# Low-rank products on scaled weights, a first query by units of 128 tokens, and key factors placed ahead of the centred rows

## The chip, the cores and the metric
The kernel runs on one core of a Trainium2 chip. The metric is the device time of one execution in microseconds (us). The core has a TensorE (PE, with its weight loads as PEld), a VectorE (DVE), a ScalarE (ACT), a GpSimd (POOL) and a SyncE (SP) that issues most plain transfers; all transfers share 16 DMA engines.

## What is computed
One inference step of a two-layer trunk over 512 prompt tokens and 64 sample tokens of width 1024. Layer 0 mixes with RWKV-7, layer 1 with a Conformer convolution; behind each comes a PEER channel mixer that fetches expert rows. The parts that matter here:

```
xx = xprev - x                               # token shift
xm = x + xx * mu[i]                          # six mixed inputs: r, k, v, w, a, g
r, k, v = xm[0..2] @ w_rkv
w = -softplus(-(w0 + tanh(xm[3] @ w1) @ w2)) - 0.5 ;  decay = exp(-exp(w))
a = sigmoid(a0 + (xm[4] @ a1) @ a2) ;  g = sigmoid(xm[5] @ g1) @ g2
kk = k*k_k / |k*k_k| ;  kf = k * (1 + (a-1)*k_a)
S = S*w + (S @ -kk)(kk*a)' + v kf' ;  y = S @ r          # per head, over tokens
yn = (y - mean(y)) * rsqrt(var(y) + eps) * ln_w + ln_b    # per head
out = ((yn + sum(r*kf*r_k) * v) * g) @ w_o
# PEER: q = xb @ w_q ; s = q . sub_keys ; two top-16 lists -> 16 experts a head
# act = gelu(u_tab[idx] . xb) ; out = sum(gate * act * v_tab[idx])
```

Everything is float32.

## The kernel before
The activations lie feature-major: eight chunks (C = 8) of 128 features by 576 tokens (N), in two halves of 288 columns for TensorE. Three parts follow one another.

**Front of the mixer** (`wkv`, after `rmsnorm`). On DVE `neighbours` writes the steps xx into K.x (L788 to L792, 35.5 us on the clock of the profile). Then `mix` (L796, 128x576) makes mixed inputs chunk by chunk: for the decay's and the rate's low-rank products into the four buffers `tmp`, two chunks in flight, and for the key into `xm[1]`; then receptance, value and, later, gate. On TensorE `first_front` takes the chunks in the same order: for each chunk the two low-rank products (L396, each with 64 output columns, each for two halves of the tokens) and the key product (L383, in `mixed`), then receptance, with the decay and rate products (`decay_and_rate`, L375 and L376) between, the norm sums (L371), value and gate. ACT applies tanh (L685) to the hidden rows, then copies and sigmoids (L640, L641). DVE takes up again with `logs` (L802) when the last decay sigmoid is there.

**Eight pairs of heads** (loop `for i in range(C)`). Each engine's list for pair i ends with work for pair n = i + 1. On DVE it ends: reciprocals (L823), `unit_key` (L832), `bonus_terms` (L836), the centred rows `yc` (L941), then `make_factors(n)` (L842 to L848: five products and a small memset that signals `factors`). On TensorE: head sums for the mean (L617), what is left of the next pair's projections, the gate product (L445), a wait for ACT's squares of yc, the variance sums (L625), and at the head of the next pair the bonus sums (L487) and then, after a wait for `factors`, the Gram products (L453 on). On ACT: `value`, the squares (L772), the gate copy (L705), the root of the variance (L778). These orders are written out by hand:

```
pe.wait_ge(act_s.sem, act_s.value(f"ysq.{i}"))   # then var.i on TensorE
...                                              # next pair: bonus.n
pe.wait_ge(dve_s.sem, dve_s.value(f"factors.{i}"))
small_gram(i, "L", at, bt, ...)
```

**Retrieval and convolution** (`retrieval_and_conv`). The prompt's first 256 tokens (half A: units 0 and 1 of 128 tokens) go first. After the norm n0A, TensorE forms query 0: `query(0, 0)` and `query(0, 1)` (L1296), each eight products of 256 columns into the same PSUM bank 7, so that the second waits for ACT's copy (L1616) of the first, then `score` (L1305) for both units, copied by ACT (L1627). DVE's `choose(0)` (L1847 to L1883) ranks keys and writes the expert indices of unit 0; then POOL issues the gathers (L1276), each of 128 rows of 8 KB, into a ring of 11 buffers. A gather into a used buffer waits until TensorE's `combine_row` (L1334) has taken the row. DVE's `dot` (L1922) reads a row as it lands. Background work (samples, output products, the convolution) is laid beside the 1152 rows by row counts. Query 1 needs the next query weights, whose load SP issues when query 0's scores are done.

Of the kernel before, what the change touches and what calls it, by code (L numbers as in the profile page):

```python
# [16 lines left out]
ALU = mybir.AluOpType  # L17
# [3 lines left out]
P = 128  # L21
D = 1024
C = D // P
# [163 lines left out]
def wkv(nc, K, I, normed, low_in, xm, y_out, hid_wa, hid_g, R, xm_at, wo_done, x_back, low2, prm, low_loaded, prm_loaded, wl):  # L187
# [45 lines left out]
    tmp = [[M.cut(N) for _ in range(2)] for _ in range(2)]  # L233
# [4 lines left out]
    mix_dve = Steps(K.sem("mix_dve"), [f"{x}{k}" for k in range(C) for x in ("rate", "key")]  # L238
                    + [f"{x}{k}" for x in ("receptance", "value", "gate") for k in range(C)])
    mix_pe = Steps(K.sem("mix_pe"), [f"hidden{k}" for k in range(C)] + ["key", "receptance", "value", "gate"])  # L240
    mix_act = Steps(K.sem("mix_act"), ["rate", "gate"])
# [84 lines left out]
    with nc.Block() as block:  # L326
# [35 lines left out]
        def _(pe):  # L362
# [24 lines left out]
            def first_front():  # L387

                pe.wait_ge(low_in, 32)
                for j in range(3):  # L390
                    pe.wait_ge(wl[j], 16)
                for k in range(C):
                    pe.wait_ge(mix_dve.sem, mix_dve.value(f"rate{k}"))
                    for s in range(2):
                        for j in range(2):
                            last = pe.matmul(ps[of_head(j), s, 0:HALF], low[:, k, of_head(j)], tmp[k % 2][j][:, of_half(s)],  # L396
                                             start=k == 0, stop=k == C - 1)
                    last.then_inc(mix_pe.at(f"hidden{k}"), 1)
                    mixed("key", K.w[0], xm[1], 4, k)
# [236 lines left out]
        def _(act):  # L636
# [47 lines left out]
            act.wait_ge(mix_pe.sem, mix_pe.value(f"hidden{C - 1}"))  # L684
# [96 lines left out]
        def _(dve):  # L781
            tt, ts, stt = dve.tensor_tensor, dve.tensor_scalar, dve.scalar_tensor_tensor

            def neighbours():
# [6 lines left out]
                for c in range(C):  # L791
                    tt(xs[:, c, :, 1:ST], hs[:, c, :, 0:ST - 1], hs[:, c, :, 1:ST], ALU.subtract)  # L792
# [45 lines left out]
            def make_factors(n):  # L838
# [6 lines left out]
                tt(rt, r_s, e_pos, ALU.mult)  # L845
                dve.drain()
                tt(bt, ba, e_neg, ALU.mult)
                dve.memset(sc_state[0], 0.0).then_inc(dve_s.at(f"factors.{n}"), 1)  # L848
# [1517 lines left out]
```

## Time and profile before
| | us |
|---|---|
| runs | 3717.39, 3720.38, 3723.23 (median 3720.38) |
| the profiled execution | 3720.96, span 3719.2 |
| PE, DVE, ACT, POOL busy | 2813.9, 2674.9, 1453.8, 1433.9 |
| gathers: first issue, last row's dot | 623.25, 3700.54 |

The front runs from 0 to 86 us, the eight pairs to 585 us, the first norm and query to 623 us, and the gathers with all that lies beside them to the end. Times in the rows are microseconds from the start of the span; a timeline row is start, length, engine, line, operation, shapes and count, and in brackets the idle time ahead of it with what ended it. A float32 product leaves two MATMUL records, so "x32" on TensorE is 16 products.

### The profile page before, as it was taken

How to read it: one execution, taken by the hardware profiler on the slowest of the kernel's cores; microseconds unless marked ns; L12 is line 12 of the kernel's file. 1: busy time of each engine (PE TensorE's matmuls, PEld its weight loads, DVE VectorE, ACT ScalarE, POOL GpSimd, SP SyncE). 2: the span in 40 equal slices, each digit the busy share in tenths (PEclk: the TensorE clock that was granted, in tenths of full speed). 3: DMA queues.
4: the chain of work that ended last, by engine and by line, in shares of the span. 5: the costliest groups of instructions: out<-in, count | busy, mean ns of one | idle time of the engine just before them, and what ended most of it. 6: DMA issues, size and time to landing. Idle time of an engine off the chain costs nothing.

```text
span 3719.2 us, 56236 instructions
## 1 busy us (share of the span) xinstructions
PE 2813.9 (76%) x20324; PEld 1333.2 (36%) x20324; DVE 2674.9 (72%) x6281; ACT 1453.8 (39%) x4371; POOL 1433.9 (39%) x1305
## 2 busy tenths in 40 slices
PE   7999996777787578787787768887886666666655
PEld 4777774323332124343332223443331222222111
DVE  7454644888676677877877778998676777777775
ACT  3434432333343344444444334444443333333333
POOL 0111111444444444434444444334454444444442
PEclk9999997888897779988798779999896877887878
DMA  2010114999999999999999999999999999999997
GB/s 91 21 40 21 40 47 161 425 426 425 426 426 427 426 427 416 382 414 421 411 420 427 427 426 425 400 374 384 396 419 426 426 426 427 426 427 426 427 426 311
DMA packets 198279, 1312.95 MB, mean 353 GB/s; under 512 B 25968, under 2 KB 34288, under 8 KB 44272
## 3 DMA queue, kind: packets, MB, share of 16 engines
q0 software_dynamic: 165888, 1208.03, 77.6%
q1 hardware_dynamic: 32112, 101.33, 7.0%
q8 instruction: 159, 2.61, 0.3%
q14 instruction: 120, 0.98, 0.1%
HBM read 1303.42 MB, written 5.86 MB: 352 GB/s over the span
## 4 chain that ended last, share of the span: by engine, by line
DMA 34%; DVE 21%; PE 19%; ACT 4%; issue 3%; DVEq 2%; POOL 1%; ACTq 1%; SPq 0%; POOLq 0%
DMA arena<-in_uv,arena 34%; DVE arena L1922 10%; PE psum L1334 8%; PE psum L1296 4%; PE psum L1494 3%; PE psum L1524 2%; DVE arena L2111 2%; ACT wbuf L1665 1%; DVE arena L1850 1%; ACT arena L1660 1%; POOL arena L1276 1%; DVE arena L2085 1%; DVE arena L1847 1%; DVE arena L1854 1%; ACT arena L1656 1%
## 5 line engine op out<-in xcount | busy, mean ns | idle before, releaser
L1334 PE MATMUL psum<-arena,wbuf 64*64 64x512 f32 (+1 forms) x8704 | 1455.5, 739 | 803.4 <-ACT wbuf L1665 797.5
L1276 POOL DMA_INDIRECT arena<-in_uv,arena x1152 | 1359.4, 1180 | 1737.6 <-PE psum L1334 1559.4
L1922 DVE SCALAR_TENSOR_TENSOR arena<-arena 128x1024 f32<-128x1024 f32 x1152 | 1392.3, 1222 | 480.5 <-DMA arena<-in_uv,arena 453.1
L1334 PEld LDWEIGHTS psum<-arena,wbuf 64*64 64x64 f32 (+1 forms) x8704 | 335.1, 153 | 1674.4 <-ACT wbuf L1665 1304.2
L1656 ACT ACTIVATE arena<-arena 128x2 f32<-128x2 f32 x576 | 117.0, 203 | 1663.3 <-DVE arena L1922 1644.0
L1665 ACT ACTIVATE wbuf<-cst,arena 128x64 f32<-128x64 f32 x1152 | 338.2, 340 | 40.8 <-issue 1.4
L1296 PE MATMUL psum<-arena,wbuf 128*128 128x256 f32 (+1 forms) x1024 | 311.8, 453 | 9.7 <-DVE arena L1933 5.8
L1660 ACT ACTIVATE arena<-arena 128x1 f32<-128x1 f32 x1152 | 276.7, 287 | 41.8 <-issue 2.4
L1296 PEld LDWEIGHTS psum<-arena,wbuf 128*128 128x128 f32 x1024 | 202.8, 208 | 170.5 <-issue 129.2
L365 PE MATMUL psum<-arena,wbuf 128*128 128x288 f32 x672 | 189.5, 414 | 0.0
L2111 DVE SCALAR_TENSOR_TENSOR arena<-arena,par 128x256 f32<-128x256 f32 x240 | 115.7, 482 | 48.3 <-ACT arena L1763 42.6
L1656 ACT ACT_TABLE_LOAD x107 | 137.3, 1283 | 19.3 <-DVE arena L1922 17.0
L1514 PE MATMUL psum<-arena 128*128 128x256 f32 (+1 forms) x512 | 137.0, 415 | 0.0
L962 POOL COPY arena<-arena 64x256 f32<-64x256 f32 x8 | 3.2, 397 | 331.6 <-DVE x L848 331.6
L365 PEld LDWEIGHTS psum<-arena,wbuf 128*128 128x128 f32 x672 | 117.9, 190 | 26.8 <-issue 2.7
L1494 PE MATMUL psum<-arena 128*128 128x320 f32 (+1 forms) x384 | 113.2, 439 | 16.7 <-ACT arena L1775 16.3
L1524 PE MATMUL psum<-arena 64*64 64x256 f32 x1024 | 123.3, 392 | 0.0
L1514 PEld LDWEIGHTS psum<-arena 128*128 128x128 f32 x512 | 93.6, 190 | 57.9 <-issue 36.8
L913 DVE SCALAR_TENSOR_TENSOR x<-psum,arena,cst 128x128 f32<-128x128 f32 x32 | 11.2, 350 | 138.4 <-PE psum L585 138.4
L1646 ACT ACT_TABLE_LOAD x79 | 101.4, 1283 | 4.9 <-issue 1.0
L1494 PEld LDWEIGHTS psum<-arena 128*128 128x128 f32 x384 | 72.0, 196 | 71.2 <-issue 34.7
L1922 DVE DVE_READ_ACCUMULATOR arena<-arena 128x1 f32 x1152 | 94.7, 82 | 0.0
(311 smaller groups left out, 3121.7 us busy)
## 6 DMA issues: line engine op xcount, KB each, us to landing
wbuf<-in_w_q SPq DMA_DIRECT2D x32, 1152.0 KB
arena<-in_uv,arena POOLq DMA_INDIRECT x1152
arena<-in_w_pw SPq DMA_DIRECT2D x16, 1024.0 KB
wbuf<-in_w_rkv SPq DMA_DIRECT2D x24, 512.0 KB, 4.4
arena<-in_w_o SPq DMA_DIRECT2D x16, 512.0 KB, 7.3
arena<-in_w_pw SPq DMA_DIRECT2D x16, 512.0 KB
x<-in_x SPq DMA_DIRECT2D x4, 576.0 KB, 7.3
arena<-in_state SPq DMA_DIRECT2D x8, 256.0 KB
```

The costliest lines, as they stand in the source:

```text
L365: last = pe.matmul(ps[:, bank, 0:HALF], K.w[j][:, k, :], src[:, k, of_half(h)], start=k == 0, stop=k == C - 1)
L1276: pool.indirect_dma_start(ring[:, g % RING, :], None, I["uv"][p // 2], bass.IndirectOffsetOnAxis(ap=idx[:, s % 4, j:j + 1], axis=0)).then_ ...
L1296: last = pe.matmul(ps[:, 7, 0:WIDTH[half]], K.w9[j][:, k, :], h[half][:, k, :], start=k == 0, stop=k == C - 1)
L1334: last = pe.matmul(ps[e * HD:(e + 1) * HD, 2 * (u % 2) + a if u < NB else 4, :], diag[t, g % DIAGS, :], ring[t, g % RING, D + e * 512:D + ...
L1494: last = pe.matmul(ps[:, BANK[c % 2], 0:WIDTH[half]], weights[c % 2][:, k, :], src[:, k, :], start=k == 0, stop=k == C - 1)
L1514: last = pe.matmul(out, wb[j][:, k, :], h[half][:, k, :], start=k == 0, stop=k == C - 1)
L1524: last = pe.matmul(part[q], tap_diags[q, k, :], ups[c % 2][q, k:k + 2 * P], start=k == 0, stop=k == PE_TAPS - 1)
L1656: act.activation(gelu[:, q], dots[:, q], ACT.Gelu)
L1660: act.activation(coef[:, c:c + 1], gelu[:, c:c + 1], ACT.Copy, scale=share[:, s % 4, j + k:j + k + 1])
L1665: act.activation(diag[:, (g + k) % DIAGS, :], K.ident2, ACT.Copy, scale=coef[:, c:c + 1]).then_inc(diag_ready, 1)
L1922: stt(out=row, in0=row, scalar=1.0, in1=tok[p % 2][:, UNITS[p % 2].index(u), :], op0=ALU.mult, op1=ALU.mult, accum_out=dots[:, g % COLS:g ...
L2111: last = stt(out=out, in0=up[:, k:k + 2 * P], scalar=K.par[:, TAP0 + k, c:c + 1], in1=out, op0=ALU.mult, op1=ALU.add)
```

## The change
It has three parts.

1. Front: the low-rank products are formed as x @ W + xx @ (mu * W). ACT writes `low_mu`, sixteen scaled copies of 128x64. TensorE runs eight chunks of the unscaled weights on the normed rows and eight chunks of the scaled ones on the steps, each chunk as two products of 128 output columns (decay and rate side by side), all before the key product. The sixteen mixes for them, `tmp`, and DVE's waits for `hidden` go.
2. Query 0: by units of 128 tokens, each of the four parts in its own PSUM bank, and the scores of unit 0 between the parts of unit 1. The ranking of unit 0 waits for its own scores only.
3. Pairs: `make_factors` is split. The three products that depend on the key (ba, kt, bt) run ahead of yc, the other two (at, rt) and the signal behind it.

```diff
             def first_front():
                 pe.wait_ge(low_in, 32)
+                for weights, rows in ((low, normed), (low_mu, xx)):
+                    if rows is xx:
+                        pe.wait_ge(mix_dve.sem, mix_dve.value("steps"))
+                        pe.wait_ge(mix_act.sem, mix_act.value("scaled"))
+                    for k in range(C):
+                        for s in range(2):
+                            last = pe.matmul(ps[:, s, 0:HALF], weights[:, k, 0:P], rows[:, k, of_half(s)],
+                                             start=rows is normed and k == 0, stop=rows is xx and k == C - 1)
+                last.then_inc(mix_pe.at("hidden"), 1)
                 for j in range(3):
                     pe.wait_ge(wl[j], 16)
                 for k in range(C):
-                    pe.wait_ge(mix_dve.sem, mix_dve.value(f"rate{k}"))
-                    for s in range(2):
-                        for j in range(2):
-                            last = pe.matmul(ps[of_head(j), s, 0:HALF], low[:, k, of_head(j)], tmp[k % 2][j][:, of_half(s)],
-                                             start=k == 0, stop=k == C - 1)
-                    last.then_inc(mix_pe.at(f"hidden{k}"), 1)
                     mixed("key", K.w[0], xm[1], 4, k)
...
+            act.wait_ge(low_in, 32)
+            for k in range(C):
+                for j in range(2):
+                    last = act.activation(low_mu[:, k, of_head(j)], low[:, k, of_head(j)], ACT.Copy,
+                                          scale=K.par[:, MU0 + 3 + j, k:k + 1])
+            last.then_inc(mix_act.at("scaled"), 1)
...
-            def make_factors(n):
+            def key_factors(n):
                 dve.wait_ge(act_s.sem, act_s.value(f"exps.{n}"))
                 if n:
                     dve.wait_ge(pool_s.sem, pool_s.value(f"s_copies.{n - 1}"))
-                stt(out=at, in0=kk, scalar=-1.0, in1=e_prev, op0=ALU.mult, op1=ALU.mult)
                 tt(ba, kk, av, ALU.mult)
                 tt(kt, kf, e_neg, ALU.mult)
+                dve.drain()
+                tt(bt, ba, e_neg, ALU.mult)
+
+            def make_factors(n):
+                stt(out=at, in0=kk, scalar=-1.0, in1=e_prev, op0=ALU.mult, op1=ALU.mult)
                 tt(rt, r_s, e_pos, ALU.mult)
-                dve.drain()
-                tt(bt, ba, e_neg, ALU.mult)
                 dve.memset(sc_state[0], 0.0).then_inc(dve_s.at(f"factors.{n}"), 1)
...
             for k in range(C):
-                if k >= 2:
-                    dve.wait_ge(mix_pe.sem, mix_pe.value(f"hidden{k - 2}"))
-                mix(3, tmp[k % 2][0], k)
-                mix(4, tmp[k % 2][1], k).then_inc(mix_dve.at(f"rate{k}"), 1)
                 mix(1, xm[1][:, k, :], k).then_inc(mix_dve.at(f"key{k}"), 1)
...
                     bonus_terms(n)
+                    dve.drain()
+                    key_factors(n)
                 dve.wait_ge(pe_s.sem, pe_s.value(f"mean.{i}"))
                 stt(out=in_two(yc[i]), in0=ps[:, 0:2, 0:T // 2], scalar=-1.0 / HD, in1=in_two(y_s),
                     op0=ALU.mult, op1=ALU.add).then_inc(dve_s.at(f"yc.{i}"), 1)
                 if more:
-                    dve.drain()
                     make_factors(n)
...
+            def first_query():
+
+                def part(name, u, j):
+                    for k in range(C):
+                        last = pe.matmul(ps[:, 2 * u + j, 0:P], K.w9[j][:, k, :], h[0][:, k, u * P:(u + 1) * P],
+                                         start=k == 0, stop=k == C - 1)
+                    last.then_inc(ask_pe.at(f"{name}{j}_0"), 1)
...
+                part("q", 0, 0)
+                part("q", 0, 1)
+                part("r", 1, 0)
+                scores("s0", 0, "q1_0")
+                part("r", 1, 1)
+                scores("t0", 1, "r1_0")
...
-            for row in range(15):
-                ask(0, row)
+            first_query()
...
-                    dve.wait_ge(ask_act.sem, ask_act.value(f"{'s' if u < NB else 't'}{q}"))
+                    dve.wait_ge(ask_act.sem, ask_act.value(f"{'s' if u < NB and (q or u == 0) else 't'}{q}"))
```

ACT's copies follow the same order as `first_query`. The next query weights are loaded when the last scores ("t0") are done.

## Rows read from the trace of the kernel before

**Rows 1.** Windows of 50 us: length, busy and count by engine, granted clock, DMA share, GB/s
```profile
650.00:700.00 50.00, 37.38 (x274) 16.95 (x270) 43.55 (x102) 16.83 (x59) 23.02 (x20) 0.88 1.01 426
...
2400.00:2450.00 50.00, 45.56 (x275) 22.08 (x276) 46.47 (x102) 21.97 (x70) 19.06 (x16) 0.90 0.88 340
```
**Rows 2.** Timeline of the front, 29 to 87 us, DVE and TensorE
```profile
29.74 4.42 DVE L788 TENSOR_TENSOR x<-arena 128x4088 f32<-128x4088 f32 x1 [0.32 <-PEq L125]
35.51 24.66 DVE L796 SCALAR_TENSOR_TENSOR arena<-x,par,arena 128x576 f32<-128x576 f32 x33
...
37.21 2.19 PE L396 MATMUL psum<-arena 128*64 128x288 f32 x8 [18.43 <-DVE arena L796]
...
59.90 0.51 PE L375 MATMUL psum<-arena 64*128 64x288 f32 x1
...
65.26 1.35 DVE L802 TENSOR_TENSOR_SCAN arena<-cst,arena 128x576 f32<-128x576 f32 x1
...
75.21 7.92 PE L383 MATMUL psum<-arena 128*128 128x288 f32 x32
...
84.95 1.14 PE L487 MATMUL psum<-arena,cst 128*128 128x288 f32 x4
...
86.02 1.63 PE L453 MATMUL psum<-arena 64*64 64x64 f32 x80
```
**Rows 3.** Windows of 1 us, TensorE alone: busy and count, granted clock, DMA share
```profile
29.00:30.00 1.00, 0.00 (x0) 0.50 0.00 0
...
40.00:41.00 1.00, 1.00 (x6) 0.90 0.00 0
...
606.00:607.00 1.00, 1.00 (x4) 0.60 0.00 0
```
**Rows 4.** Timeline between pairs 0 and 1, DVE, ACT and TensorE
```profile
140.94 0.81 DVE L836 SCALAR_TENSOR_TENSOR arena<-arena 128x576 f32<-128x576 f32 x1
141.67 0.68 DVE L941 SCALAR_TENSOR_TENSOR x<-psum,x 128x512 f32<-128x512 f32 x1
142.52 0.76 DVE L842 SCALAR_TENSOR_TENSOR arena<-arena 128x576 f32<-128x576 f32 x1 [0.17 <-issue]
...
146.09 0.17 DVE L848 MEMSET x<- 128x128 f32 x1
...
142.53 0.62 ACT L772 ACTIVATE x<-x 128x512 f32<-128x512 f32 x1
...
143.20 1.13 PE L625 MATMUL psum<-x,cst 128*128 128x256 f32 x4
144.17 1.14 PE L487 MATMUL psum<-arena,cst 128*128 128x288 f32 x4
146.31 1.63 PE L453 MATMUL psum<-arena 64*64 64x64 f32 x80 [1.01 <-DVE x L848]
```
**Rows 5.** Who waited for DVE's memset L848, us in all and times
```profile
  PE psum L453: 7.0, 7
```
**Rows 6.** Timeline of the first query, its ranking and the first gather
```profile
600.93 6.59 PE L1296 MATMUL psum<-arena,wbuf 128*128 128x256 f32 x16 [5.78 <-DVE arena L1933]
...
607.56 0.38 ACT L1616 ACTIVATE arena<-psum 128x256 f32<-128x256 f32 x1 [11.89 <-PE psum L1296]
608.09 3.69 PE L1296 MATMUL psum<-arena,wbuf 128*128 128x256 f32 x16 [0.57 <-ACT arena L1616]
...
612.25 1.16 PE L1305 MATMUL psum<-wbuf,arena 128*128 128x128 f32 x8 [0.47 <-ACT arena L1616]
...
614.08 0.49 DVE L1847 MAX8 arena<-arena 128x8 f32<-128x128 f32 x2 [9.61 <-ACT arena L1627]
...
618.48 3.72 PE L1296 MATMUL psum<-arena,wbuf 128*128 128x256 f32 x16 [2.75 <-DMA wbuf<-in_w_q]
...
623.25 1.15 POOL L1276 DMA_INDIRECT arena<-in_uv,arena  x1 [38.58 <-DVE arena L1883]
...
632.04 1.22 DVE L1922 SCALAR_TENSOR_TENSOR arena<-arena 128x1024 f32<-128x1024 f32 x1
```

More of the change, by code:

```diff
@@ L232, in wkv @@
     M = Region(K.arena, tmp_at)
-    tmp = [[M.cut(N) for _ in range(2)] for _ in range(2)]
+    low_mu = M.cut(C, P)
     assert M.at <= l_at + 4 * NB * HD and K.low_at >= g_at
@@ L237, in wkv @@
     rows_ready, shift_stored = K.sem("mix_rows_ready"), K.sem("mix_stored")
[L238 to L241, printed above, removed]
+    mix_dve = Steps(K.sem("mix_dve"), ["steps"] + [f"{x}{k}" for x in ("key", "receptance", "value", "gate") for k in range(C)])
+    mix_pe = Steps(K.sem("mix_pe"), ["hidden", "key", "receptance", "value", "gate"])
+    mix_act = Steps(K.sem("mix_act"), ["scaled", "rate", "gate"])
     p_stored, zeroed = (K.sem(f"wkv_{x}") for x in ("p_stored", "zeroed"))
@@ L683, in _ @@
             act.drain().then_inc(rows_ready, 1)
-            act.wait_ge(mix_pe.sem, mix_pe.value(f"hidden{C - 1}"))
+            act.wait_ge(mix_pe.sem, mix_pe.value("hidden"))
             act.activation(halves(hid_wa[0:64, :]), of_banks(ps, 0, slice(0, 64)), ACT.Tanh)
@@ L791, in neighbours @@
                 for c in range(C):
-                    tt(xs[:, c, :, 1:ST], hs[:, c, :, 0:ST - 1], hs[:, c, :, 1:ST], ALU.subtract)
+                    last = tt(xs[:, c, :, 1:ST], hs[:, c, :, 0:ST - 1], hs[:, c, :, 1:ST], ALU.subtract)
+                last.then_inc(mix_dve.at("steps"), 1)
                 dve.drain()
@@ L1078, in retrieval_and_conv @@
                                      K.sem("conv_stored"), K.sem("y_stored"))
[L1079 removed]
+    by_unit = ["q0_0", "q1_0", "r0_0", "s0", "r1_0", "t0"]
+    asked = by_unit + [f"{x}{q}" for q, (p, _) in enumerate(PASSES) if q
+                       for x in (("q0_", "q1_", "s") if p % 2 == 0 else ("q0_", "q1_", "s", "t"))]
     ask_pe, ask_act = Steps(K.sem("ask_pe"), asked), Steps(K.sem("ask_act"), asked)
[L1081 removed]
+    over_asked = lambda q: f"{'s' if q and PASSES[q][0] % 2 == 0 else 't'}{q}"
     each = lambda n, x: [f"{n}.{x}{c}" for c in range(C)]
@@ L1298, in query, with scores @@
                     last.then_inc(ask_pe.at(f"q{j}_{q}"), 1)
+            def first_query():
[4 more added lines that the diff above has]
+                    last.then_inc(ask_pe.at(f"{name}{j}_0"), 1)
+                def scores(name, u, query):
+                    pe.wait_ge(ask_act.sem, ask_act.value(query))
+                    for j in range(2):
+                        last = pe.matmul(ps[:, (7, 4)[u], j * NKEYS:(j + 1) * NKEYS], q_sb[:, j, u * P:(u + 1) * P], K.w9[j][:, C, :], start=True, stop=True)
+                    last.then_inc(ask_pe.at(name), 1)
+                pe.wait_ge(wq_loaded, 16)
+                pe.wait_ge(dve_b.sem, dve_b.value(f"{last_out[0]}.out{C - 1}"))
+                part("q", 0, 0)
[4 more added lines that the diff above has]
+                scores("t0", 1, "r1_0")
             def score(q, name, local):
@@ L1619, in take_query, with take_first_query, part, scores @@
                 last.then_inc(ask_act.at(f"q{j}_{q}"), 1)
+            def take_first_query():
+                def part(name, u, j):
+                    act.wait_ge(ask_pe.sem, ask_pe.value(f"{name}{j}_0"))
+                    act.activation(q_sb[:, j, u * P:(u + 1) * P], ps[:, 2 * u + j, 0:P],
+                                   ACT.Copy).then_inc(ask_act.at(f"{name}{j}_0"), 1)
+                def scores(name, u):
+                    act.wait_ge(ask_pe.sem, ask_pe.value(name))
+                    act.activation(s_sb[:, u, :], ps[:, (7, 4)[u], 0:2 * NKEYS], ACT.Copy).then_inc(ask_act.at(name), 1)
+                part("q", 0, 0)
+                part("q", 0, 1)
+                part("r", 1, 0)
+                scores("s0", 0)
+                part("r", 1, 1)
+                scores("t0", 1)
             def take_scores(q, name, u, n):
@@ L1800, in _ @@
                 pass
-            for row in range(18):
-                ask(0, row)
+            take_first_query()
             for _ in to_tokens("k0A", 0, 0, "n0A"):
```

5 lines of the change are left out of this document (2 added, 3 removed).

## The prediction
> **What bounds the kernel now.** I read from the end backwards. The windows show transfers filling all 16 DMA engines from soon after the first gather (share 1.01 at 426 GB/s), with gaps only in a few stretches of the convolutions, where the share falls to 0.88 [rows 1]. A gather is 128 rows of 8 KB, 1.05 MB, so at 426 GB/s it takes 2.46 us, and 1152 of them 2837 us of the 3096 us behind the first issue at 623.25 [rows 1, 6]. The retrieval is bound by transfers; what lies ahead of its first gather is paid in full, and none of the three edits touches anything behind it except through the time at which it starts. So the question is only when that first gather is issued. Ahead of it stand three stretches, one for each part of the change: the front, read from its timeline [rows 2], the turn from one pair of heads to the next, seven times [rows 4, 5], and the first query [rows 6].
>
> **Part 1, the front.** DVE runs the mixes without a gap from 35.51: 33 of them in 24.66 us, 0.747 us each [rows 2]. Sixteen go, 12.0 us of DVE time; value mixes now end at 35.5 + 24 x 0.747 = 53.4. But DVE next needs the decay sigmoids, whose product is on TensorE at 59.90 and again behind three more chunks, and takes up only at 65.26 [rows 2]. So TensorE becomes what is late, and its own list must be added up. It can start at 29.74 (DVE's first instruction of the same block), on the normed rows, which need no steps. Its work up to the first decay product is 32 low-rank products of 128 columns instead of 32 half-wide ones, 16 key products and 6 receptance products: 54 products, 108 records. A record of 288 columns takes 7.92 / 32 = 0.2475 us [rows 2]; that is 26.7 us. The granted clock at that point is 0.50, the lower of its two levels (1.2 instead of 2.4 GHz) [rows 3]. Before, it rose at about 40.2, 3.0 us after the first product at 37.21 [rows 2, 3]; behind the pause at 600.93 it rose at about 606.8, after 5.9 us [rows 3, 6]. Half of such a time is lost: 1.5 to 2.9 us; I take 1.9, nearer to the first since that is the same stretch. First decay product: 29.74 + 26.7 + 1.9 = 58.3 against 59.90, so **-1.6 us**, between -0.5 and -2.4. Covers: the steps are there at 35.5 and wanted at about 39.5; ACT's sixteen scaled copies, at no more than the 0.38 us of its 128x256 copy [rows 6], take at most 6.1 us from 29.7, so 35.8, also before 39.5; without that cover each us late would be a us lost. From the first decay product to the Gram products TensorE has no wait of note, so the shift is kept to 86.02.
>
> **Part 2, the first query.** From TensorE's start at 600.93 to DVE's ranking at 614.08 are 13.15 us: 6.59 for the first 16 records (the lower clock), a copy by ACT (0.38) in which TensorE stands still, 3.69, another copy, scores, and a copy of both units' scores [rows 6]. After the change 48 records of 128 columns and 4 of scores stand ahead of unit 0's ranking, and the copies of the queries hide beside TensorE's next part. A record of 128 columns costs half of one of 256: 0.206 us at the low clock (6.59 / 16 / 2), 0.115 at the high one (3.69 / 16 / 2); the score records, which have 128 columns, took 1.16 / 8 = 0.145 with their tail, which is the upper bound [rows 6]. With the clock rising after 3.0 us: 14.6 records, then 37.4 x 0.115, together 7.3 us; after 5.9 us: 8.6 us; between them 7.95. On top come 0.2 of tail, a 128x256 copy of 0.38 and two handovers of about 0.05: 8.6 us. The gain is 13.15 - 8.65 = 4.5; with the upper bound of a record and the late clock 10.0 us, a gain of 3.1; at best 5.2. I take **-4.4 us**. The nine us of ranking (614.08 to 623.25) stay. What is moved past something here is the load of the next query weights: it waits for unit 1's scores, now some 1.5 us earlier than before (68 + 4 records and one more ACT copy), so the second query, which waited 2.75 us for these weights, and the softmax behind it come only 1.5 to 2.5 us earlier, and so does the first dot (632.04) [rows 6]. That does not cost the gain: eleven gathers, 27 us of transfers, can be outstanding before the first combined row is needed, and that row comes within about 10 us of the first dot; the DMA engines don't run dry.
>
> The Trainium skill ("TensorE: Matmul & The Clock Gate", Part 1) says that the low clock is the resting state and that activity releases it. The trace agrees, 0.50 after pauses and a rise within 3.0 and 5.9 us of work [rows 3, 6]. By it, more and shorter products after a pause change nothing as long as they are back to back; had the clock stayed low throughout the new query, 52 x 0.206 + 0.7 = 11.4 us, its gain would be 1.7 us.
>
> **Part 3, the turn between pairs.** DVE is not waiting there: bonus 140.94, yc 141.67, the five factor products from 142.52 and the memset at 146.09 follow one another [rows 4]. The split only exchanges order. Same instructions, same two drains: `factors` comes when it did, within 0.1 us, and nothing is gained on DVE. yc, though, now stands behind three products. The five products with their drain take 146.09 - 142.52 = 3.57, so 0.71 each, three 2.14; the bonus ends 0.81 after its start, the drain with its waits costs 0.17: yc starts 3.12 after the bonus product instead of 0.73, **2.4 us later** [rows 4]. Behind yc are queued: ACT's squares (142.53), then its gate copy and root; TensorE's variance sums (143.20), and behind these on the same engine the next pair's bonus sums (144.17) and the Gram products [rows 4]. The Gram products follow the bonus sums by 1.07 us when nothing else is late (84.95 to 86.02) [rows 2]. So they could have begun at 145.24 and began at 146.31: a slack of 1.07, seen as 1.01 us of idle [rows 4], and in all seven turns (7.0 us, 7 times) [rows 5]. New start: 144.17 + 2.39 + 1.07 = 147.63, **+1.3 us a turn**; if the 0.18 us between yc and the squares was ACT still at work and shrinks to 0.08, +1.2. Everything after the Gram products hangs on them in a chain. Seven turns: 7 x 1.25 = **+8.8 us**, bounds 8.0 and 9.5. The root of the variance comes 2.4 us later too and has room: DVE's normalisation that reads it stands behind the next pair's first level of products.
>
> **Sum.** -1.6 - 4.4 + 8.8 = +2.8 us on the profiled execution's own time of 3720.96: 3723.8. The median of the runs is 3720.38, 0.6 below it, so 3723.2. About 0.2% (7.4 us) is what a measurement of this kernel can tell from no change.
>
> **The rivals.**
> - *The wait at the turn is hidden* (the bonus sums, or what the Gram products wait for, have more slack than I see, so part 3 costs nothing). Then 3720.4 - 6.0 = 3714.4. Against it speaks that the idle in front of the Gram products is 1.0 us in every turn and the delay 2.4 [rows 4, 5]. Chance 0.14, for a small further gain that takes it under 3713 some 0.1.
> - *The whole 2.4 us is paid at each turn*: `factors` comes late by as much as the slack, because the two last products stand behind yc and its wait and pay both the drain and the handover from the mean again. From 1.07 us of such lateness on, the slack is gone: 7 x 2.4 = 16.8, so 3720.4 - 6.0 + 16.8 = 3731.2, slower than before. For it: a gap of 0.17 appears in front of L842 already [rows 4], and nothing excludes more gaps of the kind. Against it: the head sums for the mean are long done. Chance 0.12.
> - *The gathers gain only what the dots gain*, some 2 us in place of 4.4, or the front gains nothing. 3725.6, and 3727.2 with both. For it: the first dot is led by the softmax, not by the transfers. Against it: the DMA share of 1.01 in what follows [rows 1]. Chance 0.12.
> - *TensorE's clock falls in the wider gap at the turn.* The gap grows from 1.0 to about 2.4 us. Each fall would cost some 2 us, so 3723.2 + 14 = 3737. A pause of 2.75 us before the second query left the clock up [rows 6]. Chance 0.03.
> - *Noise behind the first gather*: the background work meets other gaps of the transfers in the convolutions [rows 1], a few us either way. Chance 0.09.
>
> **How the numbers follow.** The forecast, 3723.2 with its own bounds 3720 to 3727, has 0.50. The range that leaves 2 in 10 out reaches from the hidden turn, 3714, to just under the fully paid one, 3730. Faster by over 0.2% means under 3713: a part of the first rival and of the noise, 0.12. Slower by over 0.2% means over 3727.8: the second and fourth rival and the upper tails of the others, 0.25. The rest, 0.63, is within 0.2%.
>
> **What would show it.** In the profile after: the first decay product at about 58.3; the Gram products of pair 0 at about 84.4; the distance from one pair's Gram products to the next's up by 1.25 us, with TensorE's idle before the variance sums and released by ACT's squares, and none released by the memset; yc 3.1 us after the bonus product; ranking 8.6 us after the query's start; the first gather at 623.25 - 1.6 + 8.8 - 4.4 = 626.0. I am wrong if the pairs keep their distance, if the low-rank products wait for ACT or run past 48 us, or if the end doesn't move with the first gather.

## The result and the profile after

| | before | after |
|---|---|---|
| median of 20 runs each, taken in turn on one chip | 3722.01 | 3726.20 |
| lowest and highest | 3717.39, 3724.74 | 3716.73, 3732.63 |
| the profiled execution, its span | 3720.96, 3719.2 | 3726.45, 3724.7 |
| PE, DVE, ACT, POOL busy | 2813.9, 2674.9, 1453.8, 1433.9 | 2793.7, 2663.5, 1458.7, 1416.3 |
| first gather issued | 623.25 | 625.42 |

The ratio of after to before, estimated from all the runs, is 1.0014, with a 95% interval of 1.0007 to 1.0020: +5.2 us, between +2.6 and +7.4 (the two medians differ by 4.2). That is slower by a small amount, and within 0.2% of no change. The forecast was 3723.2 us with a range from 3714 to 3730; the measured 3726.2 lies in the range, 3.0 us above the forecast. Of these 3.0 us, 1.6 are the kernel before itself: the forecast was built on a median of 3720.38, and over 20 runs it was 3722.01.

**The front after** (timeline of DVE, ACT and TensorE; columns as in [rows 2]):

```profile
29.10 3.93 ACT L686 ACTIVATE arena<-arena,par 128x64 f32<-128x64 f32 x16 [10.16 <-PEq L125]
29.12 4.42 DVE L796 TENSOR_TENSOR x<-arena 128x4088 f32<-128x4088 f32 x1 [0.32 <-PEq L125]
29.12 9.60 PE L395 MATMUL psum<-arena 128*128 128x288 f32 x32 [10.96 <-PEq L125]
...
34.91 17.59 DVE L805 SCALAR_TENSOR_TENSOR arena<-x,par,arena 128x576 f32<-128x576 f32 x24
38.56 7.92 PE L395 MATMUL psum<-x,arena 128*128 128x288 f32 x32
46.32 10.88 PE L382 MATMUL psum<-arena,wbuf 128*128 128x288 f32 x44
...
57.13 0.51 PE L374 MATMUL psum<-arena 64*128 64x288 f32 x1
...
62.27 1.36 DVE L811 TENSOR_TENSOR_SCAN arena<-cst,arena 128x576 f32<-128x576 f32 x1 [9.69 <-ACT arena L642]
...
82.19 1.13 PE L489 MATMUL psum<-arena,cst 128*128 128x288 f32 x4
...
83.25 1.63 PE L455 MATMUL psum<-arena 64*64 64x64 f32 x80
```

This block began at 29.12, 0.62 us earlier than in the profile of before. So I compare distances from its start. The decay product stands 28.01 us behind it (before 30.16), the Gram products 54.13 (before 56.28): 2.15 us earlier, without a wait between the low-rank products and the key product. From the decay product to the Gram products it is 26.12 us in both. DVE's 9.69 us of idle ahead of the scan is where the sixteen mixes went.

**The turn between pairs 0 and 1 after** (timeline of DVE, ACT and TensorE, to be laid beside [rows 4]):

```profile
138.46 0.81 DVE L845 SCALAR_TENSOR_TENSOR arena<-arena 128x576 f32<-128x576 f32 x1
139.43 0.76 DVE L851 TENSOR_TENSOR arena<-arena 128x576 f32<-128x576 f32 x1 [0.16 <-issue]
...
140.94 0.76 DVE L854 TENSOR_TENSOR arena<-arena 128x576 f32<-128x576 f32 x1
141.61 0.68 DVE L951 SCALAR_TENSOR_TENSOR x<-psum,x 128x512 f32<-128x512 f32 x1
142.22 0.75 DVE L857 SCALAR_TENSOR_TENSOR arena<-arena 128x576 f32<-128x576 f32 x1
142.33 0.63 ACT L780 ACTIVATE x<-x 128x512 f32<-128x512 f32 x1 [2.18 <-DVE x L951]
...
143.01 1.13 PE L627 MATMUL psum<-x,cst 128*128 128x256 f32 x4 [2.34 <-ACT x L780]
143.61 0.17 DVE L859 MEMSET x<- 128x128 f32 x1
143.98 1.14 PE L489 MATMUL psum<-arena,cst 128*128 128x288 f32 x4
...
145.05 1.63 PE L455 MATMUL psum<-arena 64*64 64x64 f32 x80
```

The centred rows (L951) start 3.15 us behind the bonus product (L845), ACT waits 2.18 us for them, TensorE waits 2.34 us for ACT's squares. The Gram products follow the bonus sums by 1.07 us: the memset had started 1.44 us before them, at 143.61. It comes 5.15 us behind the bonus product, as before (140.94 to 146.09), so the factors are not late. Over all turns, the waits between 83 and 585 us (who waited for whom: us in all, times, the longest) show the same; TensorE's wait for the memset, 7.0 us in seven turns before [rows 5], has left the list.

```profile
PE psum L627 <- ACT x L780: 16.3, 7, 2.3
```

The distance from one pair's Gram products to the next's was 60.31 us in the undisturbed turns before and is 61.53 now. One turn is dearer, and for another reason: between pairs 2 and 3 the granted clock falls (timeline of TensorE, then windows of 1 us: length, busy and count, granted clock, DMA share, GB/s):

```profile
266.58 1.13 PE L627 MATMUL psum<-x,cst 128*128 128x256 f32 x4 [2.33 <-ACT x L780]
...
267.55 1.78 PE L489 MATMUL psum<-arena,cst 128*128 128x288 f32 x4
...
269.26 2.53 PE L455 MATMUL psum<-arena 64*64 64x64 f32 x80
```

```profile
266.00:267.00 1.00, 0.42 (x2) 1.00 0.79 275
267.00:268.00 1.00, 1.00 (x6) 0.94 0.15 36
268.00:269.00 1.00, 1.00 (x3) 0.50 0.00 0
...
270.00:271.00 1.00, 1.00 (x39) 0.50 0.00 0
271.00:272.00 1.00, 1.00 (x40) 0.85 0.00 0
```

The wait is the same 2.33 us as in the other turns. The clock is still at 2.4 GHz when TensorE takes up again and drops to 1.2 GHz over a microsecond later. The bonus sums take 1.78 instead of 1.14 us and the Gram products 2.53 instead of 1.63; the distances on both sides of these Gram products are 62.47 and 63.24 instead of 61.53, 2.65 us more together.

**The first query after** (timeline of DVE, ACT, TensorE and GpSimd, beside [rows 6]):

```profile
606.55 8.50 PE L1315 MATMUL psum<-arena,wbuf 128*128 128x128 f32 x48 [5.78 <-DVE arena L1983]
...
614.88 0.61 PE L1322 MATMUL psum<-wbuf,arena 128*128 128x128 f32 x4
...
615.53 0.39 ACT L1663 ACTIVATE arena<-psum 128x256 f32<-128x256 f32 x1 [0.17 <-PE psum L1322]
615.95 0.49 DVE L1897 MAX8 arena<-arena 128x8 f32<-128x128 f32 x2 [5.86 <-ACT arena L1663]
...
624.23 6.41 PE L1307 MATMUL psum<-arena,wbuf 128*128 128x256 f32 x16 [3.60 <-DMA wbuf<-in_w_q]
...
625.42 1.15 POOL L1287 DMA_INDIRECT arena<-in_uv,arena  x1 [35.34 <-DVE arena L1933]
...
639.42 1.22 DVE L1972 SCALAR_TENSOR_TENSOR arena<-arena 128x1024 f32<-128x1024 f32 x1
```

Ranking starts 9.40 us behind the query's start (13.15 before), the first gather 9.47 behind that (9.17). These 0.3 us go with part 1: the distance is 9.47 to 9.49 us in all nine profiles of kernels with it and 9.16 or 9.17 in all five without (in e1, of the next section, DVE pauses 0.29 us ahead of one of the index searches, with nothing in the profile that it waits for). The second query waits 3.60 us for its weights, and here the clock falls in the wait, at 622.9: 6.41 us instead of 3.72. So the first dot comes 14.0 us behind the first gather instead of 8.8.

### The profile page after: what moved, and what is told of

Its sections match the earlier page's. It is cut to its first block, busy times and chain, and to the rows that moved or that the text cites. A ratio compares the mean times of both kernels' runs of the same rounds, so it can differ in the third digit from the quotient of the medians.

```text
span 3724.7 us, 56303 instructions
## 1 busy us (share of the span) xinstructions
PE 2793.7 (75%) x20356; PEld 1337.5 (36%) x20356; DVE 2663.5 (72%) x6265; ACT 1458.7 (39%) x4390; POOL 1416.3 (38%) x1305
## 4 chain that ended last, share of the span: by engine, by line
DMA 36%; DVE 21%; PE 17%; ACT 4%; issue 3%; DVEq 2%; POOL 1%; ACTq 1%; SPq 0%; POOLq 0%
DMA arena<-in_uv,arena 35%; DVE arena L1972 10%; PE psum L1368 7%; PE psum L1307 3%; PE psum L1528 2%; DVE arena L2161 2%; PE psum L1558 2%; POOL arena L1287 1%; ACT wbuf L1716 1%; DVE arena L1900 1%; DVE arena L2135 1%; ACT arena L1711 1%; DVE arena L1897 1%; DVE arena L1904 1%; ACT arena L1707 1%
## 5 line engine op out<-in xcount | busy, mean ns | idle before, releaser
L1368 PE MATMUL psum<-arena,wbuf 64*64 64x512 f32 (+1 forms) x8704 | 1439.5, 731 | 828.6 <-ACT wbuf L1716 827.7
L1287 POOL DMA_INDIRECT arena<-in_uv,arena x1152 | 1341.6, 1165 | 1752.4 <-PE psum L1368 1584.1
L1307 PE MATMUL psum<-arena,wbuf 128*128 128x320 f32 (+1 forms) x992 | 297.8, 447 | 4.2 <-DMA wbuf<-in_w_q 3.6
L1307 PEld LDWEIGHTS psum<-arena,wbuf 128*128 128x128 f32 x992 | 193.1, 205 | 162.0 <-issue 118.1
L2161 DVE SCALAR_TENSOR_TENSOR arena<-arena,par 128x256 f32<-128x256 f32 x240 | 115.8, 482 | 48.1 <-ACT arena L1814 41.9
L1707 ACT ACT_TABLE_LOAD x107 | 137.3, 1283 | 19.3 <-DVE arena L1972 17.6
L364 PEld LDWEIGHTS psum<-arena,wbuf 128*128 128x128 f32 x672 | 117.9, 190 | 26.8 <-issue 2.7
L1972 DVE DVE_READ_ACCUMULATOR arena<-arena 128x1 f32 x1152 | 94.8, 82 | 0.0
```

What stands on the lines that cost most here:

```text
L364: last = pe.matmul(ps[:, bank, 0:HALF], K.w[j][:, k, :], src[:, k, of_half(h)], start=k == 0, stop=k == C - 1)
L1287: pool.indirect_dma_start(ring[:, g % RING, :], None, I["uv"][p // 2], bass.IndirectOffsetOnAxis(ap=idx[:, s % 4, j:j + 1], axis=0)).then_ ...
L1307: last = pe.matmul(ps[:, 7, 0:WIDTH[half]], K.w9[j][:, k, :], h[half][:, k, :], start=k == 0, stop=k == C - 1)
L1368: last = pe.matmul(ps[e * HD:(e + 1) * HD, 2 * (u % 2) + a if u < NB else 4, :], diag[t, g % DIAGS, :], ring[t, g % RING, D + e * 512:D + ...
L1707: act.activation(gelu[:, q], dots[:, q], ACT.Gelu)
L1972: stt(out=row, in0=row, scalar=1.0, in1=tok[p % 2][:, UNITS[p % 2].index(u), :], op0=ALU.mult, op1=ALU.mult, accum_out=dots[:, g % COLS:g ...
```

## The experiments

Each time is compared with runs of the kernel before on the same chip, taken between; a column "us" gives the recorded ratio's distance from 1 in microseconds. "Pairs" is the time from the Gram products of pair 0 to those of pair 7, which holds the seven turns; it was 423.83 us before and is 433.87 after. All of it comes from the timelines.

### One part alone, and two of the three

e1_front_only is the changed kernel with the old factors and the old query:

```diff
-                    dve.drain()
-                    key_factors(n)
                 dve.wait_ge(pe_s.sem, pe_s.value(f"mean.{i}"))
...
-            first_query()
+            for row in range(15):
+                ask(0, row)
```

> Only part 1 of the change (low-rank products on scaled weights); pairs and first query as before. My theory (TensorE's list bounds the front): Gram products of pair 0 start some 2.2 us earlier after the same start of the block, pairs 60.3 us apart as before, first gather 2 us earlier, time 2 us under before. Rival (the front's gain is taken back at a later wait): pair 0 earlier, first gather not.

e2_query_only is the kernel before with `first_query`, its score copies and the wait of `choose` from the change:

```diff
-            for row in range(15):
-                ask(0, row)
+            first_query()
```

> Only part 2 (first query by units). My theory: ranking starts 9.4 us after the query's first product in place of 13.2, the first gather 3.8 us earlier; the second query starts later than a ranking earlier would let it, with TensorE's clock down after the wait for its weights, so the first dot is not earlier but some 1 to 2 us later than before. If the end follows the gathers the time is 3.8 us under before; if it follows the first dot, 0 to 2 us above before.

e3_factors_only is the kernel before with the split:

```diff
                     bonus_terms(n)
+                    dve.drain()
+                    key_factors(n)
                 dve.wait_ge(pe_s.sem, pe_s.value(f"mean.{i}"))
...
                 if more:
-                    dve.drain()
                     make_factors(n)
```

> Only part 3 (key factors ahead of the centred rows). My theory: pairs 61.5 us apart in place of 60.3, seven times, so 8.5 us over before, first gather 8.5 us later; TensorE waits some 2.3 us for ACT's squares at every turn, and where its clock falls in such a wait a turn costs one more us. Rival (the turn is hidden, and the second query is what costs): pairs 60.3 us apart and no change of the time.

e4_front_and_query is the changed kernel without the split.

> Parts 1 and 2 without part 3. My theory: 8.5 to 10 us under the changed kernel, so 4 to 6 us under before, pairs 60.3 us apart. If the end follows the first dot, it is about 0 to 1 us under before and the changed kernel's excess is only partly that of the pairs.

e12_front_again and e13_factors_again are e1 and e3 once more, on another occasion.

> The kernel with part 1 alone once more, since its first timing (1.0003, 0.9994 to 1.0012) does not tell 2 us from none. My theory: Gram products of pair 0 start 54.2 us behind the start of the block in place of 56.3 to 57.7, and the time is 2 to 3 us under before. Rival (the gain is lost behind the first gather): the same 54.2, and no difference of the time again.

> The kernel with part 3 alone once more, on the same chip as the run of part 1. My theory: 7 x 1.2 = 8.5 us for the order and 1 to 3 us for each time that TensorE's clock falls in the wait at a turn, of which there were two of seven in the first profile: 10 to 15 us over before, and every turn above 61.9 us in the profile is one with such a fall or a single stall. If the part costs 8.5 alone, 8 to 9 us over.

| kernel | median | ratio to before, 95% | us | pairs | Gram of pair 0 behind the block's start | ranking behind the query's start | first gather |
|---|---|---|---|---|---|---|---|
| e1, part 1 | 3721.57 | 1.0003 (0.9994, 1.0012) | +1.1 | 423.41 | 54.26 | 13.28 | 620.12 |
| e12, part 1 | 3721.02 | 1.0002 (0.9993, 1.0010) | +0.7 | 423.38 | 54.52 | 13.31 | 621.18 |
| e2, part 2 | 3714.29 | 0.9987 (0.9978, 0.9996) | -4.8 | 425.42 | 57.69 | 9.27 | 619.28 |
| e3, part 3 | 3736.25 | 1.0046 (1.0032, 1.0060) | +17.1 | 436.64 | 57.73 | 13.22 | 636.84 |
| e13, part 3 | 3738.39 | 1.0045 (1.0032, 1.0058) | +16.7 | 440.06 | 57.69 | 13.26 | 642.67 |
| e4, parts 1 and 2 | 3716.82 | 0.9986 (0.9977, 0.9995) | -5.2 | 423.10 | 54.69 | 9.39 | 617.91 |

Part 2 gives some 5 us, part 3 costs some 17 us alone and 10.4 us beside the other two (5.2 + 5.2, after against e4). Part 1 shortens the front in every profile (54.0 to 54.7 us from the block's start to the Gram products with it, 56.3 to 57.7 without), and the time of the kernel not measurably in two measurements. -1.6 lies within both intervals, so a small gain isn't excluded. But nothing points to one: both ratios are above 1, and e4, measured together with e2 and differing from it by part 1 alone, has the same ratio within 0.0001 and the higher median (3716.82 against 3714.29). e4 is the version to keep: its lead on the kernel before is 5.2 us, between 1.9 and 8.6.

Part 3 alone costs about twice the 8.8 us of the forecast. The pairs' own distances give a large part of the reason. In e3 the shortest turns take 61.51, as in the changed kernel; but there are two falls of the clock, like the one above, and the turns beside them take 3.8 and 2.3 us more. Of the 3.8 us, 1.28 are a stall in pair 1 that has nothing to do with the clock: the profiles of before and of e2 have it in the same turn, at the full clock (61.59 instead of 60.31). In e13 there are three falls, and the five turns beside them take 9.1 us more, all together, than five of 61.53, the same stall included. So a fall costs 2.3 to 2.7 us. The profiled execution of e3 (3731.78 us) was the fastest of its five; how many falls the others had, no profile shows.

### Is it the wait, or the clock in the wait?

e11_filled_wait is e3 with nine idle products of 128 columns ahead of TensorE's wait for the squares, so that the wait is worked through and not idled through:

```diff
                     gate_terms(i + 1)
+                    for _ in range(9):
+                        pe.matmul(ps[:, 2, 0:P], K.headones, K.ident, start=True, stop=True)
                 pe.wait_ge(act_s.sem, act_s.value(f"ysq.{i}"))
```

> Part 3 alone (as in the run of the key factors alone, which was some 15 us over before), with nine idle products of 128x128 on TensorE at each turn, in the wait for ACT's squares (18 records, about 2 us, less than the 2.3 us of the wait; their result is not used). If the excess over 7 x 1.2 = 8.5 us comes from TensorE's clock falling in that wait, no fall is left between the pairs, all turns are 61.5 us but for single stalls, and the time is 8 to 10 us over before. If it comes from elsewhere, it stays at about 15.

Measured: 3729.46 us, ratio 1.0026 (1.0014 to 1.0039), +9.7 us instead of e3's +17.1. The variance sums start in the same place, but TensorE's idle ahead of them is 0.33 us (timeline of TensorE, then the sum of that wait over the turns):

```profile
142.80 2.17 PE L624 MATMUL psum<-cst 128*128 128x128 f32 x18
145.29 1.13 PE L627 MATMUL psum<-x,cst 128*128 128x256 f32 x4 [0.33 <-ACT x L774]
146.26 1.14 PE L487 MATMUL psum<-arena,cst 128*128 128x288 f32 x4
147.33 1.63 PE L453 MATMUL psum<-arena 64*64 64x64 f32 x80
```

```profile
PE psum L627 <- ACT x L774: 2.6, 7, 0.7
```

The short turns are as long as in e3 (61.53 to 61.54 in three of seven; the stall in pair 1 is there too, 62.80), and the clock doesn't fall between pairs. So the late squares cost 1.22 us a turn whatever TensorE does meanwhile, which makes 8.5 of the 9.7 us. The falls of the clock behind the idle wait make up the rest of e3's price as far as the profiles go: the pairs take 433.13 us here, 436.64 in e3 and 440.06 in e13. The times agree with it, but the intervals of e3 (11.9 to 22.3 us) and of e11 (5.2 to 14.5) overlap.

### Is it the order on TensorE, and does the price follow the delay?

e5_bonus_first keeps the changed kernel and puts the next pair's bonus sums ahead of the wait for the squares:

```diff
                     gate_terms(i + 1)
+                    bonus_sums(i + 1)
                 pe.wait_ge(act_s.sem, act_s.value(f"ysq.{i}"))
```

> The changed kernel with the next pair's bonus sums on TensorE ahead of the wait for ACT's squares and of the variance sums. My theory (the delay of the centred rows is paid because the bonus sums stand behind the variance sums): only the variance sums (0.97 us) are then left behind the late squares, the Gram products start about 0.3 us after their old time, pairs 60.5 us apart in place of 61.5, 6 to 7 us under the changed kernel. If factors themselves come late (the rival in which the whole delay is paid), the pairs stay at 61.5.

e6_four_ahead puts a fourth product ahead of the centred rows:

```diff
                 tt(bt, ba, e_neg, ALU.mult)
+                stt(out=at, in0=kk, scalar=-1.0, in1=e_prev, op0=ALU.mult, op1=ALU.mult)
 
             def make_factors(n):
-                stt(out=at, in0=kk, scalar=-1.0, in1=e_prev, op0=ALU.mult, op1=ALU.mult)
                 tt(rt, r_s, e_pos, ALU.mult)
```

> The changed kernel with a fourth product (at) ahead of the centred rows: the dose. My theory: the slack is used up, so each further product is paid whole, pairs 0.67 us further apart, 62.2 in place of 61.5. If factors come late by the handover and not by the order, no change.

Measured: e5 3719.23 us, 0.9999 (0.9989 to 1.0009); five of its turns take 60.55 to 60.57, the other two 60.86 and 61.57. That is 5.6 us under the changed kernel, where 6 to 7 were expected. e6, a single execution: 3734.28 us; its shortest turn is 62.19, the others 62.84 to 64.97, with four falls of the clock at the turns. The turn of e5 between pairs 0 and 1 (timeline of DVE and TensorE):

```profile
141.05 1.13 PE L481 MATMUL psum<-arena,cst 128*128 128x288 f32 x4
...
142.14 0.69 DVE L954 SCALAR_TENSOR_TENSOR x<-psum,x 128x512 f32<-128x512 f32 x1
...
143.54 1.13 PE L630 MATMUL psum<-x,cst 128*128 128x256 f32 x4 [1.36 <-ACT x L783]
144.13 0.17 DVE L862 MEMSET x<- 128x128 f32 x1
...
144.60 1.63 PE L455 MATMUL psum<-arena 64*64 64x64 f32 x80
```

The bonus sums now fill part of the wait; only the variance sums stand between the squares and the Gram products. 0.97 of the 1.22 us come back at each turn. In e6 the wait is 3.0 instead of 2.33 us (21.0 us in seven turns, by the same view as above), one product's 0.67, and the shortest turn is longer by 0.66. So the price of a turn is the delay of yc less the slack in front of the Gram products, in both directions.

### The late second query

In every kernel that has part 2 and loads the weights as before, the first dot comes 13.6 to 14.0 us behind the first gather. e7_weights_early is e4 with the weights of query 1 loaded in two pieces, the first as soon as its half of the buffer is free:

```diff
+                if q == 1:
+                    sp.wait_ge(ask_pe.sem, ask_pe.value("r0_0"))
+                    sp.dma_start(K.w9_both[:, 0:C, :], I["w_q"][0, 1][:, 0:C, :]).then_inc(wq_loaded, 16)
+                    sp.wait_ge(ask_pe.sem, ask_pe.value("t0"))
+                    sp.dma_start(K.w9_both[:, C:, :], I["w_q"][0, 1][:, C:, :]).then_inc(wq_rest, 16)
+                    return
```

> Parts 1 and 2 without part 3, and the second query's first eight weight chunks are loaded as soon as unit 1's first part is done, the rest behind the last scores. My theory (the end follows the gathers, not the first dot): the second query starts some 3 us earlier with TensorE's clock up, the first dot comes 5 us or more earlier (8.5 to 9.5 us after the first gather in place of 13.8), the twelfth and later gathers of the first thirty too, and the time stays within 1.5 us of the run without it. If the first dot sets the end, 5 us under it.

Measured: 3716.31 us, 0.9990 (0.9980 to 1.0000); e4 had 0.9986. The second query starts without a wait and the first dot stands 8.8 us behind the first gather (timeline of TensorE, GpSimd and DVE):

```profile
608.92 3.62 PE L1311 MATMUL psum<-arena,wbuf 128*128 128x256 f32 x16
...
613.89 1.15 POOL L1289 DMA_INDIRECT arena<-in_uv,arena  x1 [34.97 <-DVE arena L1937]
...
622.68 1.22 DVE L1976 SCALAR_TENSOR_TENSOR arena<-arena 128x1024 f32<-128x1024 f32 x1
```

The dots came 5 us nearer to the gathers, and the time is the same within its interval: the wait for the weights was not on the path. The times at which gathers are issued show the same from the other side. Against the kernel before (GpSimd's timelines, us):

| gather | after | e1 | e2 | e4 | e7 | e12 | e13 |
|---|---|---|---|---|---|---|---|
| first | +2.2 | -3.1 | -4.0 | -5.3 | -9.4 | -2.1 | +19.4 |
| 480th | -1.9 | -6.4 | -6.9 | -5.7 | -12.3 | -2.8 | +16.0 |
| 720th | +0.2 | -5.7 | -6.8 | -5.4 | -9.7 | -2.5 | +16.5 |
| 1001st | +4.0 | -3.4 | -5.5 | -4.0 | -8.3 | -0.8 | +17.7 |
| last | +2.4 | -5.1 | -6.2 | -4.8 | -8.2 | -2.3 | +17.3 |
| end of the span | +5.5 | -1.8 | -4.9 | -3.9 | -4.8 | +0.5 | +19.2 |

The twelfth gather, the first that needs a combined row, was issued 7.4 us later in the changed kernel than before, the eighteenth 0.8 and the thirtieth 1.6 us later, less than the first one's 2.2: the late dots are taken up within a few gathers. Over the rest, the end follows the first gather within 4.6 us in all the kernels; e7 is the furthest off, with a first gather 4.0 us ahead of e4's and an end only 0.9 us ahead. What moves it by those us is added among the convolutions, where transfers have gaps [rows 1], and behind the last gather (from its issue to the end of the span 38.3 to 41.9 us in these kernels, 38.5 in the profile of before). One profiled execution of each kernel can't tell whether an edit or chance did that.

The first gather itself also moves by a stretch that no part of the change touches. From pair 7's Gram products to the first query's first product the profiles have between 87.2 us (e7) and 94.8 (e10); before has 91.1, after 89.4. In this stretch too TensorE's clock falls, and stays down for longer or shorter: between 4 and 40 us behind those Gram products it is low for 3.4 us in all in four profiles, whose stretch takes 87.2 to 90.0 us (e2, e3, e6, e7), and for 17 to 20.5 us in six, which take 91.1 to 94.8 (before, e5, e9, e10, e11, e13). e3 and e13 are the same kernel, with 3.4 and 20.5 us. So a first gather from one profile can't be read to better than some 4 us either way. The -4.0 of e2 equals the query's gain only because 3.4 us less in this stretch stand against 3.3 us more ahead of it, and 3.9 of the 9.4 us of e7 come from here.

### A version with neither wait

If the factors come whole ahead of yc, and the variance sums behind the first Gram products, neither list should wait for the other. e9_factors_first does this with parts 1 and 2; e10_all adds e7's load.

```diff
                     bonus_terms(n)
+                    dve.drain()
+                    make_factors(n)
                 dve.wait_ge(pe_s.sem, pe_s.value(f"mean.{i}"))
...
                 small_gram(i, "LT", bt, at, (4, 5), ((0, 0, 0, 0), (1, 1, 1, 0)))
+                if i:
+                    variance(i - 1)
...
                     act.activation(L_low[HD:P, e], by_block(ps[HD:P, bank, NB * HD:2 * NB * HD]), ACT.Copy).then_inc(act_s.at(f"gram_L{e}.{i}"), 1)
+                if i:
+                    root_of(i - 1)
```

> The opposite order to part 3, with parts 1 and 2: all factor products ahead of the centred rows, and on TensorE the variance sums behind the first two groups of the next pair's Gram products (the root on ACT behind its copies of them), so that nothing that the Gram products need waits for the centred rows. My theory: the Gram products wait for the factors alone, which come one short product and a drain (about 0.7 us) earlier than in the kernel before; pairs 59.6 us apart in place of 60.3, 4 to 5 us under the kernel with parts 1 and 2, so some 9 us under before. Rival (the order is not what costs, or the late root holds up the next Gram group): pairs at 60.3 or above.

> The same with the second query's weights loaded in two pieces. My theory: pairs 59.6 us apart, first dot 9 us behind the first gather, time as in the run without the early weights within 2 us. If the first dot counts, 5 us under it.

Measured: e9 3725.28 us, 1.0013 (1.0004 to 1.0022); e10 3727.55 us, 1.0017 (1.0008 to 1.0026). Both are slower than before, and than e4 by 10 to 11.5 us, where 4 to 5 us less than e4 were expected: the expectation missed, and its rival named the reason. The first turn takes 59.79 us in e9 and 59.71 in e10, nearly the 59.6 of the theory; all later ones take 61.42 or more. In e9, between pairs 4 and 5 (timeline of ACT, TensorE and DVE):

```profile
389.23 1.63 PE L455 MATMUL psum<-arena 64*64 64x64 f32 x80 [1.59 <-DVE x L867]
...
390.79 1.13 PE L480 MATMUL psum<-x,cst 128*128 128x256 f32 x4
...
391.61 0.38 ACT L734 ACTIVATE arena<-psum 64x256 f32<-64x256 f32 x1
...
392.02 0.69 ACT L726 ACTIVATE x<-psum,eps 128x512 f32<-128x512 f32 x1
392.76 2.95 PE L516 MATMUL psum<-arena 64*128 64x128 f32 x48 [0.84 <-ACT x L726]
...
393.95 3.68 DVE L909 TENSOR_TENSOR arena<-psum,cst 128x512 f32<-128x512 f32 x6 [1.45 <-PE psum L516]
```

The next Gram products (L516) now have to wait for ACT's root (L726), which reads the variance sums, and the root stands behind ACT's copies of the first ones. They start 3.53 us behind the first Gram products; where nothing stands between the two it is 1.56 (83.38 to 84.94 in pair 0 of e9, and the same in the changed kernel). That is 1.97 us lost in every pair but the first; a turn is longer by 1.11 (61.42 against 60.31), so what the new order won in front of the first Gram products was only some 0.9. The wait was moved, not removed. It explains the pairs, 5.8 us longer than e4's in both profiles (428.88 and 429.04 against 423.10). Another 3.8 us in e9 and 4.3 in e10 stand behind the pairs, in the stretch between pair 7 and the query, whose length varies with the clock in the other kernels too; whether the new order brings that about, two profiles don't show.

## Why the prediction was right, and where its steps were off

**What bounds the kernel.** Right, with a scatter: in every kernel the end moved with the first gather, to within 4.6 us. e3 and e13 (first gather +13.6 and +19.4, span +10.8 and +19.2) and e2 and e4 (-4.0 and -5.3, span -4.9 and -3.9) are the clearest. e7 shows that a first dot 5 us nearer to the gathers buys nothing that can be measured.

**Part 1, the front.** The mechanism was right: no wait between the low-rank and the key products, scaled copies and steps in time. The low-rank products ended at 46.3, not past 48. The decay product came 28.01 us behind the block's start where the forecast had 28.6, since the clock rose 3.2 us after the first product and cost 1.3 and not 1.9. So the front came out at -2.15 by its profile, inside the bounds of -0.5 to -2.4. The shift was kept to the Gram products, as forecast. Whether it reaches the end isn't shown: alone it timed at +1.1 and +0.7 us, with intervals of some 3 us to each side, and beside part 2 it added no gain either. The step not borne out is that what is won ahead of the first gather is won in full: 0.3 us of it went between ranking and first gather, which the sum put at nothing, and the rest is lost behind or hidden in the scatter; which of the two stays open.

**Part 2, the first query.** Right in kind, a little too large: 3.75 us and not 4.4, since ranking began 9.40 and not 8.65 us behind the query's start. The term that was mis-sized is the clock's rise. It came 6.1 us after the first product, at 612.64 (windows of 1 us of TensorE after; columns as above; the first row is from the front, where it came 3.2 us after, at 32.36):

```profile
32.00:33.00 1.00, 1.00 (x5) 0.82 0.00 0
...
611.00:612.00 1.00, 1.00 (x6) 0.50 0.00 0
612.00:613.00 1.00, 1.00 (x9) 0.68 0.00 0
```

I had taken the middle of 3.0 and 5.9; with 5.9 the same sum gives 9.3. The late side was the row of this very place [rows 3, 6]. I also had the first dot 1.5 to 2.5 us earlier. It came 1.8 us later, counted from the query's start, because the next weights landed no sooner (17.7 us behind it, before 17.6; their load was issued 0.7 us sooner, not 1.5, and took 0.8 us longer) and the clock fell in TensorE's wait. That cost nothing that the times show (e7), for the reason given in the forecast.

**Part 3, the turn.** The mechanism was right in each link: yc 3.15 us behind the bonus product (forecast 3.12), the wait for the squares on TensorE, the factors no later than they were, the memset out of the list of waits, the slack of 1.07 us used up, 1.22 us a turn (forecast 1.25). e5 and e6 moved the price as that working says. The term that was missing is the clock. I gave a fall in the wider gap 3 in 100, since one pause of 2.75 us had left the clock up [rows 6], and held it for a matter of all seven turns or none. It is a matter of some: one of seven in the changed kernel, two and three in e3 and e13, at 2.3 to 2.7 us each. One pause that leaves the clock up says little about seven, and not even much about itself: the same pause left the clock up in e3 and e11 (2.81 and 2.83 us) and not in e13 (2.77).

**The sum.** The pairs took 10.0 us longer (forecast 8.8), the front 2.15 less (1.6), the query 3.75 less (4.4), and 0.3 us came between ranking and gather (0). That is +4.4 where the forecast had +2.8. The first gather was forecast at 626.0 and came at 625.42; that it comes out so close is luck, since the block began 0.6 us earlier and the stretch from pair 7 to the query was 1.65 us shorter, neither of them in the forecast. Of the rivals, the hidden turn fell with e3; the fully paid turn fell with the 61.53; that of the gathers that gain only what the dots gain fell with e2 and e7; the clock's fall came true in part. The forecast of 3723.2 is 3.0 us low. 1.6 of that is the starting value. The change itself was forecast at +2.8 and measured at +5.2 (2.6 to 7.4): the one fall of the clock, 2.65 us, would fill the difference, but 2.8 lies within the interval, so the times alone don't show that anything is missing; the profiles do.

## What to carry to other kernels

When an instruction is moved ahead of another on one engine, follow the one that is pushed back through every in-order list behind it: here three products on DVE delayed the two variance sums on TensorE, and with them work for the next pair that needed neither. Price the idle gap twice, once as the delay less the slack behind it, and once for TensorE's clock; if the gap can't be removed, other due work belongs in it, and e5's bonus sums recovered 0.97 of 1.22 us a turn. Where one part of a change costs more than the others bring, timing each part alone finds it, which the sum of the whole doesn't show.

## What the runs showed of the hardware

- A wait of 2.33 us (2.70 in one turn each of e3 and e13) in a stretch in which TensorE is otherwise busy was at times enough for its granted clock to fall from 2.4 to 1.2 GHz, and at times not: in one turn of seven (after), two (e3), three (e13), four with waits of 3.0 us (e6). It did not fall at any turn with waits of 1.0 us (before), 1.36 us (e5) or 0.7 us and less (e11), nor at the 49 turns of e1, e2, e4, e7, e9, e10 and e12, with at most 1.6 us.
- At the turns the fall came after the wait, not in it. In the changed kernel work was resumed at 266.58 and the clock fell at about 267.9, from when it stayed low until about 271.3; all ten falls came 0.7 to 1.3 us behind the resumption. In the wait for the second query's weights (3.60 us, after) it fell in the wait, some 2.2 us behind TensorE's last product.
- That second wait, nearly the same in four kernels, left the clock up three times (2.75 us in before, 2.81 in e3, 2.83 in e11) and not the fourth (2.77 in e13). With 2.91 and 2.94 us (e1, e12) it fell both times.
- Behind a pause the rise took from 3.2 (the front after) to 6.1 us (the first query after).
- Sixteen scaled copies of 128x64 on ACT took 3.93 us, 0.25 each.
